# Chunk matrices interleaved with a projection, the router stage split by halves inside the output projection, and a first expert product placed ahead of the branch

**Profiler page.** The page is one execution under the profiler, slowest core; times in us unless marked ns, Lnnn a source line. Parts: engine busy times, 40 slices in busy tenths (PEclk is TensorE's granted clock), DMA queues, the critical chain, the costliest instruction groups (busy, mean ns, idle before and its releaser), DMA issues.

```text
span 1247.6 us, 14604 instructions
## 1 busy us (share of the span) xinstructions
PE 1162.5 (93%) x5623; PEld 550.3 (44%) x5623; DVE 345.3 (28%) x756; ACT 225.7 (18%) x402; POOL 56.9 (5%) x102
## 2 busy tenths in 40 slices
PE   6999799997999999899999999999999999999996
PEld 5877698652333333333333333333333333333342
DVE  1361864631222223222222222222322222222232
ACT  3233121111121111111111111111111121111123
POOL 7003700000000000000000000000000000000000
PEclk9999899988999999999999999999999999999999
DMA  9400103885999999999999999999999999999950
GB/s 325 171 1 20 41 2 150 335 319 226 423 429 429 429 428 428 429 429 429 428 428 429 429 429 429 429 429 429 429 429 429 428 427 429 428 429 429 429 234 34
DMA packets 41811, 431.99 MB, mean 346 GB/s; under 512 B 5268, under 2 KB 8664, under 8 KB 16664
## 3 DMA queue, kind: packets, MB, share of 16 engines
q1 hardware_dynamic: 41784, 431.63, 82.6%
HBM read 430.57 MB, written 1.05 MB: 346 GB/s over the span
## 4 chain that ended last, share of the span: by engine, by line
PE 56%; DMA 37%; DVE 4%; issue 1%; ACT 1%; SPq 0%; POOL 0%; DVEq 0%; ACTq 0%
PE ps L1143 52%; DMA ring<-in_w_dram 37%; DVE t L1084 1%; PE ps L1157 1%; PE ps L1558 1%; DVE ring L866 1%; PE ps L1510 1%; PE ps L1358 1%; DVE ay L1097 0%; DVE ay L1093 0%; PE ps L1568 0%; DVE ring L871 0%; DMA xb<-in_x_dram 0%; DVE ay L1089 0%; PE ps L1244 0%
## 5 line engine op out<-in xcount | busy, mean ns | idle before, releaser
L1143 PE MATMUL ps<-ring,ay 128*64 128x512 f32 x1024 | 242.3, 616 | 37.4 <-DMA ring<-in_w_dram 35.0
L1143 PE MATMUL ps<-ring,gqk 128*64 128x512 f32 x1024 | 224.6, 596 | 9.1 <-issue 5.8
L1079 DVE COPY t<-ps 128x512 f32<-128x512 f32 x32 | 22.1, 692 | 524.2 <-PE ps L1143 524.2
L1143 PEld LDWEIGHTS ps<-ring,ay 128*64 128x64 f32 x1024 | 72.6, 140 | 181.9 <-issue 136.4
L1143 PEld LDWEIGHTS ps<-ring,gqk 128*64 128x64 f32 x1024 | 78.9, 138 | 151.7 <-issue 146.1
L702 ACT ACTIVATE t<-ps 128x512 f32<-128x512 f32 x32 | 19.1, 597 | 367.0 <-PE ps L1143 367.0
L1143 PE MATMUL ps<-ring,bu 128*128 128x512 f32 (+1 forms) x224 | 83.8, 533 | 1.1 <-DVE bu L759 1.0
L1143 PE MATMUL ps<-bu,ring 128*128 128x256 f32 (+2 forms) x328 | 69.5, 374 | 1.0 <-DVE bu L757 1.0
L1143 PE MATMUL ps<-lg,gqk 128*64 128x512 f32 x256 | 61.4, 622 | 5.8 <-issue 5.8
L1143 PE MATMUL ps<-yb,ohgt 64*128 64x512 f32 x264 | 65.6, 615 | 0.1
L1143 PEld LDWEIGHTS ps<-bu,ring 128*128 128x128 f32 (+1 forms) x328 | 60.2, 191 | 11.0 <-DVE bu L757 1.4
(11 more groups left out here) (295 smaller groups left out, 921.3 us busy)
## 6 DMA issues: line engine op xcount, KB each, us to landing
ring<-in_w_dram SPq DMA_DIRECT2D x128, 2048.0 KB, 24.3
lg<-in_w_dram SPq DMA_DIRECT2D x16, 2048.0 KB, 25.9
ka<-in_w_dram SPq DMA_DIRECT2D x16, 2048.0 KB, 28.3
bu<-in_w_dram SPq DMA_DIRECT2D x16, 2048.0 KB, 29.2
bkv<-in_w_dram SPq DMA_DIRECT2D x16, 2048.0 KB, 31.2
ring<-in_w_in_dram SPq DMA_DIRECT2D x5, 2048.0 KB, 17.5
ring<-in_w_out_dram SPq DMA_DIRECT2D x1, 4096.0 KB, 12.8
ring<-in_w_ple_gate_dram SPq DMA_DIRECT2D x1, 4096.0 KB, 33.8
```

The source lines that it names most:

```text
L1079: dve.tensor_copy(HS[:, 512:1024].rearrange("p (j q) -> p j q", j=4), bank(5).rearrange("p (q j) -> p j q", j=4)).then_inc(hs1, 1)
L1143: return pe.matmul(out_, lhs, rhs, start=start, stop=stop, skip_group_check=shared)
```

**Timings so far.**

| | us |
|---|---|
| median of 3 runs | 1248.39 |
| lowest, highest | 1244.37, 1248.87 |
| the profiled execution's own time | 1249.29 |
| its span | 1247.6 |
| PE busy in the span | 1162.5 (93%) |
| DVE busy | 345.3 (28%) |
| ACT busy | 225.7 (18%) |
| POOL busy | 56.9 (5%) |

**Task.**

```python
u = rmsnorm(h, norm_mix)
proj = u @ w_in                                   # one combined input projection
y_rw = rwkv7_mix(token_shift(proj[..., :RW_COLS], shift_mu), ...)   # 8 heads x 64, done in chunks
y_gla = gla_mix(proj[..., RW_COLS:], ...)         # 4 heads, chunks of 64; uses the g columns of proj
h = h + concatenate([y_rw, y_gla], -1) @ w_out    # output projection
u = rmsnorm(h, norm_ffn)

# mixture of experts: 32 experts, top 4
logits = u @ w_router + b_router
top_v, top_i = top_k(logits, 4)
gates = softmax(top_v)
for e in range(32):                               # tokens sorted by expert in the reference
    hgl = x_e @ w1[e] + b1[e]                     # w1[e]: 1024 x 2048, 8 MB
    act = (clip(hgl[:, 1024:], -7, 7) + 1) * swish(min(hgl[:, :1024], 7), 1.702)
    out += gate_e * (act @ w2[e] + b2[e])         # w2[e]: 1024 x 1024, 4 MB
h = h + out

u = rmsnorm(h, norm_ple)
h = h + sigmoid(u @ w_ple_gate) * (p @ w_ple)
out = rmsnorm(h, norm_final)
```

**Modification.** Four things are done.

- Chunk matrices: the eight units are made in another order (`MAT_ORDER`), with the `gg` projection cut into eight pieces, one behind each unit. VectorE writes the masked matrix straight into X_ in one operation for both heads, where before it wrote TAB in two and GpSimd made X_ from it; the banks are others.
- Router: the last quarter of the output projection is done by token tile and by half, and the transposes of the residual stand between its pieces. The logits are made with the router's weights as the stationary operand, in four partial sums on 32 partitions each, which a product with a stacked identity (ID4) adds up. The top-4 selection is done for each token tile by itself, and the one-hot of expert 0 comes ahead of the gates. norm_ffn is multiplied into the router's weights once.
- The transposes of b1 stand between the two parts of the output projection, and the loads of w1 chunks that wait for a buffer there are ordered anew: (1, 1, 3) and (0, 0, 3) come before (1, 1, 1).
- TensorE's first w1 product stands ahead of the branch; the zeroing products (`open_sums`), the transposes of the gates and the branch follow it. The loop's items are cut into `w1_stage` and `w2_stage`, and the last pair of experts is written out behind the loop.

```diff
@@ -55,6 +55,9 @@
 START = 1
 GO = (5, 7)
 TOK_ORDER = (0, 1, 4, 5, 6, 7, 2, 3)
+MAT_ORDER = (2, 3, 4, 5, 6, 7, 0, 1)
+MAT_BANKS = ((4, 5), (2, 3))
+GG_ORDER = ((0, 1), (1, 1), (0, 0), (1, 0))
...
@@ -348,10 +352,13 @@
             load_w1(0, 0, 1)
             sp.wait_ge(o_ps, 1)
             sp.wait_ge(bv_ok, 1)
-            sp.dma_start(B1R[0:NE, :], b1[0]).then_inc(brow_in, 16)
+            sp.dma_start(B1R[0:NE, :], b1[0]).then_inc(b1_in, 16)
             load_w2(0, 1)
             sp.wait_ge(y_gla, 1)
             load_w1(1, 1, 0)
+            sp.wait_ge(b1_ps, 1)
+            load_w1(1, 1, 3)
+            load_w1(0, 0, 3)
             sp.wait_ge(ys_ok, 1)
             for half in range(2):
                 sp.dma_start(YS[64 * half:64 * half + NE, :], b2[0, :, 512 * half:512 * (half + 1)]).then_inc(brow_in, 16)
@@ -359,12 +366,9 @@
             sp.wait_ge(xt_ps, 2 * KC)
             load_w1(1, 1, 1)
             sp.wait_ge(wout_used, 1)
-            for c in range(2, W1C):
-                load_w1(0, 0, c)
-            sp.wait_ge(lg_ps, 1)
+            load_w1(0, 0, 2)
+            sp.wait_ge(lg_ps, 3)
             load_w1(1, 1, 2)
-            sp.wait_ge(b1_ps, 1)
-            load_w1(1, 1, 3)
...
@@ -504,10 +511,9 @@
             pool.memset(SM[:, 121:122], 0.0).then_inc(gla_el, 1)
             pool.wait_ge(gla_el, 1)
-            for u in range(8):
+            for n, u in enumerate(MAT_ORDER):
                 m2 = slice(2 * u, 2 * u + 2)
-                pool.wait_ge(mat_ok, u + 1)
-                link(pool.tensor_tensor(X_[:, m2, :], TAB[:, m2, :], D1L[:, :].unsqueeze(1).broadcast_to([P, 2, P]), ALU.mult))
+                pool.wait_ge(mat_ok, n + 1)
                 signal(pool.tensor_tensor(X_[:, m2, :], X_[:, m2, :], ID[:, :].unsqueeze(1).broadcast_to([P, 2, P]), ALU.add), x1_ok)
...
+            act.wait_ge(xt_ps, 2 * KC + 1)
+            act.activation(UT3[:, 0:4, 0:P], bank(0).rearrange("p (k w) -> p k w", k=4), ACT.Copy).then_inc(ut_a, 1)
+            act.wait_ge(scaled, 2)
+            act.activation(T34[:, 1024:1536], XB3[:, 1, 0:512], ACT.Square, accum_out=SM[:, 112:113]).then_inc(rstd_sq, 1)
+            act.wait_ge(lg_ps, 1)
+            act.activation(LP[:, 0], bank(4)[:, 0:P], ACT.Copy).then_inc(lp_ok, 1)
+            act.wait_ge(scaled, 3)
+            link(act.activation(T34[:, 1536:2048], XB3[:, 1, 512:1024], ACT.Square, accum_out=SM[:, 9:10]))
+            act.wait_ge(xt_ps, 2 * KC + 4)
+            act.activation(UT3[:, 4:6, P:2 * P], bank(3)[:, 0:256].rearrange("p (k w) -> p k w", k=2), ACT.Copy).then_inc(ut_a, 1)
+            act.wait_ge(rs_ok, 1)
+            act.activation(SM[:, 11:12], SM[:, 9:10], ACT.Sqrt, bias=SM[:, 113:114], scale=1.0 / D).then_inc(rstd_sq, 1)
+            act.wait_ge(lg_ps, 3)
+            act.activation(LP[:, 1], bank(5)[:, 0:P], ACT.Copy).then_inc(lp_ok, 1)
             for t in range(TT):
-                act.wait_ge(scaled, t + 1)
-                link(act.activation(T34[:, 1024:2048], XB3[:, t, :], ACT.Square, accum_out=SM[:, 8 + t:9 + t]))
-            act.activation(SM[:, 10:12], SM[:, 8:10], ACT.Sqrt, bias=EPS, scale=1.0 / D).then_inc(rstd_sq, 1)
-            transposed(2, "norm_ffn")
-            act.wait_ge(lg_max, 1)
-            for t in range(TT):
+                act.wait_ge(lg_max, t + 1)
                 act.activation(RT8[1][:, t, 0:NE], RT8[0][:, t, 0:NE], ACT.Exp, bias=SM[:, 100 + t:101 + t]).then_inc(lg_exp, 1)
-            act.wait_ge(gtt_ps, 1)
-            act.wait_ge(zero_ps, 2)
-            act.activation(OHGT[:, :], bank(7)[:, 0:T], ACT.Copy).then_inc(gt_ok, 1)
             act.wait_ge(gathered, 1)
             act.activation(XGR, bank(6), ACT.Copy).then_inc(xgr_ok, 1)
...
             mk1 = MK[:, :]
-            for u in range(8):
-                t, h = u // 4, u % 4
-                b0 = 4 * ((u + 1) % 2)
-                dve.wait_ge(mat_ps, u + 1)
+            for n, u in enumerate(MAT_ORDER):
+                b = MAT_BANKS[n % 2]
+                m2 = slice(2 * u, 2 * u + 2)
+                dve.wait_ge(mat_ps, n + 1)
+                if u == 0:
+                    dve.wait_ge(gg_ps, 1)
+                signal(dve.tensor_tensor(X_[:, m2, :], bank(6, 2).rearrange("p (j w) -> p j w", j=2)[:, :, 0:P],
+                                         D1L[:, :].unsqueeze(1).broadcast_to([P, 2, P]), ALU.mult), tab_ok)
                 for j in range(2):
-                    m = 8 * t + 2 * h + j
-                    signal(dve.tensor_tensor(MT[:, m, :], bank(b0 + j), mk1, ALU.mult))
-                    signal(dve.tensor_tensor(TAB[:, m, :], bank(b0 + 2 + j)[:, 0:P], SL[:, :], ALU.mult))
+                    signal(dve.tensor_tensor(MT[:, 2 * u + j, :], bank(b[j]), mk1, ALU.mult))
                 settle()
-                m2 = slice(8 * t + 2 * h, 8 * t + 2 * h + 2)
+                settle(tab_ok)
                 dve.tensor_tensor(XT_[:, m2, :], MT[:, m2, 0:P], D1U[:, :].unsqueeze(1).broadcast_to([P, 2, P]), ALU.mult).then_inc(mat_ok, 1)
+            dve.wait_ge(att_ps, 1)
+            for j in range(2):
+                signal(dve.tensor_tensor(ATT[:, :, j:GH:2, :], bank(6 + j).rearrange("p (t h w) -> p t h w", t=TT, h=2),
+                                         MK[:, P:2 * P].unsqueeze(1).unsqueeze(1).broadcast_to([P, TT, 2, P]), ALU.mult), att_ok)
             dve.wait_ge(x1_ok, 8)
             dve.wait_ge(x1t_ok, 8)
...
-            transposed(2, "norm_ffn")
-            dve.wait_ge(rstd_sq, 2)
-            link(dve.reciprocal(SM[:, 24:26], SM[:, 10:12]), rs_ok)
+            dve.wait_ge(b1_ps, 1)
+            dve.wait_ge(gvg_ok, 4)
+            link(dve.tensor_copy(B1T.rearrange("p e c g -> p g c e"), bank(2).rearrange("p (g c e) -> p g c e", g=2, c=8)), b1_ok)
+            dve.wait_ge(wout_ps, 1)
+            signal(dve.tensor_tensor(XB3[:, 0, :], bank(4, 2), XB3[:, 0, :], ALU.add), scaled)
+            dve.wait_ge(wout_ps, 2)
+            signal(dve.tensor_tensor(XB3[:, 1, 0:512], bank(6), XB3[:, 1, 0:512], ALU.add), scaled)
+            dve.wait_ge(xt_ps, 2 * KC + 2)
+            dve.tensor_copy(UT3[:, 4:8, 0:P], bank(1).rearrange("p (k w) -> p k w", k=4)).then_inc(ut_v, 1)
+            dve.wait_ge(xt_ps, 2 * KC + 3)
+            dve.tensor_copy(UH, bank(2).rearrange("p (k w) -> p k w", k=4)).then_inc(ut_v, 1)
+            dve.wait_ge(wout_used, 1)
+            signal(dve.tensor_tensor(XB3[:, 1, 512:1024], bank(7), XB3[:, 1, 512:1024], ALU.add), scaled)
+            dve.wait_ge(rstd_sq, 3)
+            signal(dve.tensor_scalar(SM[:, 113:114], SM[:, 112:113], 1.0 / D, EPS, ALU.mult, ALU.add), rs_ok)
+            signal(dve.reciprocal(SM[:, 24:25], SM[:, 10:11]))
+            dve.wait_ge(xt_ps, 2 * KC + 5)
+            dve.tensor_copy(UT3[:, 6:8, P:2 * P], bank(0)[:, 0:256].rearrange("p (k w) -> p k w", k=2)).then_inc(ut_v, 1)
             dve.wait_ge(masks, 5)
-            dve.wait_ge(lg_ps, 1)
             lg, ex, mr, ms, top = RT8[0], RT8[1], RT8[2], RT8[3], RT8[4]
-            for t in range(TT):
-                signal(dve.scalar_tensor_tensor(out=lg[:, t, 0:NE], in0=bank(6)[:, NE * t:NE * (t + 1)], scalar=SM[:, 24 + t:25 + t],
-                                                in1=BR[:, :], op0=ALU.mult, op1=ALU.add))
+            def select(t):
+                dve.wait_ge(lg_ps, 2 * t + 2)
+                link(dve.scalar_tensor_tensor(out=lg[:, t, 0:NE], in0=bank(6 + t)[:, 0:NE], scalar=SM[:, 24 + t:25 + t],
+                                              in1=BR[:, :], op0=ALU.mult, op1=ALU.add))
+                link(dve.max(top[:, t, 0:8], lg[:, t, 0:NE + 4]))
+                signal(dve.tensor_scalar(SM[:, 100 + t:101 + t], top[:, t, 0:1], -1.0, None, ALU.mult), lg_max)
+                link(dve.memset(top[:, t, 4:8], NEG))
+                link(dve.match_replace(mr[:, t, 0:NE + 4], top[:, t, 0:8], lg[:, t, 0:NE + 4], 2 * NEG))
+                signal(dve.tensor_tensor(ms[:, t, 0:NE], mr[:, t, 0:NE], lg[:, t, 0:NE], ALU.not_equal), sel_ok)
             settle()
-            for t in range(TT):
-                signal(dve.max(top[:, t, 0:8], lg[:, t, 0:NE + 4]))
-            settle()
-            link(dve.tensor_scalar(SM[:, 100:102], top[:, :, 0:1].rearrange("p t o -> p (t o)"), -1.0, None, ALU.mult), lg_max)
-            link(dve.memset(top[:, :, 4:8], NEG))
-            for t in range(TT):
-                signal(dve.match_replace(mr[:, t, 0:NE + 4], top[:, t, 0:8], lg[:, t, 0:NE + 4], 2 * NEG))
-            settle()
-            signal(dve.tensor_tensor(ms[:, :, 0:NE], mr[:, :, 0:NE], lg[:, :, 0:NE], ALU.not_equal), sel_ok)
+            select(0)
+            dve.wait_ge(rstd_sq, 4)
+            link(dve.reciprocal(SM[:, 25:26], SM[:, 11:12]), rs_ok)
+            select(1)
...
+            dve.wait_ge(pos_ps, 1)
+            pp = RT8[5]
+            link(dve.scalar_tensor_tensor(out=pp[:, :, 0:NE], in0=bank(4)[:, 0:TT * NE].rearrange("p (t e) -> p t e", t=TT),
```

(228 more changed lines are left out.)

62 lines of the change are left out of this document (26 added, 36 removed).

**Effect.** Change in run time: -0.44%.

The changed kernel takes 1242.17 us (median of 20 runs, 1237.48 to 1250.64) against 1247.74 us for the kernel before (20 runs, 1243.19 to 1249.36). The ratio is 0.9956, with a 95% interval of 0.9944 to 0.9969: about 0.4% faster. The profiled execution has a span of 1240.8 us, 6.8 us less than before. Forecast were 1227 us and a gain of 1.7%.

A forecast was written before the change was run, and what follows sets the result against it. The prediction took the refilling of expert weight buffers to bound the kernel. It summed 9 us (chunk matrices) and 13 us (router) to 22 us, less perhaps 1 us for the last pair: 1227 us, 1217 to 1239 in 8 of 10 cases.

The forecast's parts named there:

- Its ground: From about 447 us on the kernel waits for expert weights, so the end moves only as far as weight-buffer refilling moves.
- the chunk matrices: Stage between gate projection and inversion: interleaved, TensorE sets the pace at about 1.75 + 1.4 us a unit; 9 us gained.
- The router's term: Projection's end to first w1 product: first refill 19 us earlier, w2 refill about 11, about 13 us reach the end.
- the way to the first w1 product: Router chain from the output projection's end: first w1 product near 270 instead of 289.54, before the chunk matrices' 9 us.
- the way from it to the w2 product: Expert 0: branch, zeroing and gate transposes now stand between w1 and w2, so the w2 refill is only about 11 us earlier.
- 2 us more were let through to the end: Router's gain at the end: about 13 us reach it, though the w2 refill is put only about 11 us earlier.
- the strongest way to 1256 us: Queue idle until after the branch and written-out pair stalling TensorE eat both gains; slower by over 0.5% got 0.04.
- 5 us of idle time in its own sum: Between the w1 and w2 refills of expert 0 the DMA queue idles some 5 us.
- b1's transposes were listed as 2 us: Router: b1's transposes, 2 us, done earlier, as part of the new chain to a first product near 270.
- The branch was priced at 4.94 us: Router: the branch's 4.94 us of issue go behind the first w1 product, between w1 and w2 of expert 0.
- The zeroing was priced at 2 us: Expert 0: zeroing, taken as 2 us, now stands between w1 and w2 and delays the w2 refill.
- The last pair written out: End of the kernel, behind the last loads: code of the written-out last pair costs perhaps 1 us, with TensorE on the path.

**Why the prediction was wrong.**

The prediction had the sign right (faster) and the size wrong: 1227 us, a gain of 21 us, where the kernel came to 1242.17 us, a gain of 5.6 us. Its ground was right: from about 447 us on the kernel waits for weights, and the end moves as the refilling of buffers moves. Of the gains on the way there, the chunk matrices were nearly right. The router's term failed, 13 us forecast to reach the end, where the w2 refill came 0.8 us later for it: the way to the first w1 product was counted too short by 6.6 us, the way from it to the w2 product by 5 us, and 2 us more were let through to the end without a ground.

**The main cause of the outcome.** The gain is that of the chunk matrices, behind which the inversion of these matrices starts 7.6 us earlier; with the gate projection put back ahead of the units, most of the gain was gone (1246.14 us). Nothing of the router's gain reaches the end, because the branch and the zeroing products were moved in between the w1 and the w2 product of the first expert. The first w1 product starts 20.5 us earlier (269.07 for 289.54), but the way from it to the first w2 product grew from 20.6 to 34.3 us, so the first w2 refill came only 6.8 us earlier (307.20 for 313.99), and the span fell by 6.8 us; from that refill to the end pass 933.6 us in both kernels. The DMA queue, full of w1 refills until about 295 us, then ran at 64 GB/s for 13 us. The prediction had such an idle queue as the strongest way to 1256 us, and as 5 us of idle time in its own sum. Holding the first w1 refills back by 10 us changed nothing (1242.01 us); putting the early product back behind the branch made the changed kernel faster (1236.66 us); leaving the branch out gave 1231.05 us.

**Chunk matrices.** Foretold were 9 us, on the ground that TensorE would set the pace of the interleaved stage at about 1.75 + 1.4 us a unit. It did, at 3.2 us a unit, and the inversion started 7.6 us earlier. The forecast was nearly right in size, and its reason was the larger part of it: with the projection put back ahead of the units, the stage, from the transposes in front of it to the inversion, grew from 35.4 to 39.9 us, where it took 43.2 before. So the interleaving gave 4.5 us, and the cheaper masking and what else stayed gave 3.3 us, for which the prediction had no term.

**The first w1 product.** Without the chunk matrices' share it was foretold near 270 us, 19 us earlier; it came at 269.07 + 7.6 = 276.7, 12.9 us earlier. The step that failed was in walking along the new chain. The prediction gives this walk as one figure, so which of its pieces the author had too small stays open; the traces show two stretches that are longer than it left room for. First, the output projection ends later: b1's transposes were listed as 2 us taken out of the router, but they stand ahead of the projection's last part on the same chain (2.10 us at 237.09), and transposes of the residual now stand inside that part. The projection's last products end at 254.72 + 1.88 = 256.6, which is 264.2 without the chunk matrices' share, for 260.65 before: 3.5 us later, and not at the same time. Second, from there to the first w1 product pass 12.5 us, where 270 - 260.65 leaves 9.3: TensorE still waits 0.2 to 0.9 us for VectorE or ScalarE at seven places, some 4.5 us in all, and the gather runs at a lowered clock, 3.35 us where it takes 1.94 at the full one, as measured with the zeroing products put into TensorE's waits. The products themselves were not made fewer: in float32 each product of 512 columns is two matmul records, and the 13.99 us of the last part before are 32 records of 16 products, 0.87 us a product; after, the same 32 records stand there in three pieces. The Trainium skill, in "FP8 and Floating Point Precision", section "TensorE Precision Notes", says that true FP32 takes four passes through the array. By that rule a product of 512 columns is 2048 columns' time, an estimate of 0.85 us at 2.4 GHz; the trace agrees with its 0.87 us.

**From the w1 to the w2 product.** The prediction did see that the branch, the zeroing and the transposes of the gates would stand there, and put the w2 refill only about 11 us earlier for the router. Measured, it was 0.8 us later for the router (6.8 us earlier in all, less the 7.6 of the chunk matrices). Of these 11.8 us, 6.6 are the first product's lateness, told above. The other 5 are terms mis-sized in this stretch, which grew by 13.7 us where some 8.5 were allowed (19.5 less 11):

- The branch was priced at 4.94 us, the "issue" piece in the chain of the kernel before. That piece is only what was left of it behind other work; the engine's own timeline before has 5.80 us of idle time at that place. Behind the early product it is 7.87 us, since the weights that the early product sets moving are in the way: with all refills held until the branch was done, the time from the last condition to the first matmul behind the branch fell from 7.45 to 4.6 us.
- The zeroing was priced at 2 us and took 3.70. It is four products of 512 columns, eight records; at the 0.87 us a product of the output projection, 3.5 us could have been read from the trace before.
- The gather behind the branch took 3.68 us, where it takes 1.90 with the product behind the branch: it follows the 7.87 us of idle time and runs at a granted clock of 0.50, the lower of the two levels, 1.2 GHz:

```profile
296.00:300.00 4.00, 3.56 (x8) 0.78 (x8) 0.00 (x0) 0.00 (x0) 0.00 (x0) 0.50 0.06 20
```

These three are 2.9, 1.7 and 1.8 us. They add to more than 5 because the forecast had some 1.6 us for the gates' transposes and their copy, which took 0.4 us outside the idle time.

**From the w2 refill to the end.** The prediction let 13 us of the router's gain reach the end although it had the w2 refill only 11 us earlier, as if 2 us of w1 refills still under way in the old kernel had been hiding it. The kernel gave no such bonus: the refill came 6.8 us earlier and the span is 6.8 us shorter.

**The last pair written out.** One us was allowed for it; from the last expert's w1 product to the end pass 77.2 us before and 77.1 after.

On the branch the Trainium skill has a rule, in "Runtime: NRT & Kernel Launch", section "Instruction fetch mechanics": a taken branch to code outside of the window of instructions at hand forces a DMA fetch before the engine can go on. The traces agree: without the branch the idle time in this place fell from 7.87 to 1.43 us, and the time that the branch takes depends on what else the DMA engines are carrying, 7.45 us with weights under way and 4.6 us without.

**What to carry to other kernels.**

In a kernel that a stream of loads bounds, ask of an early product which buffer it frees, what the queue will want next, and when that comes free: the queue here ran dry between the w1 and the w2 refills, and all that was gained at the first buffer was lost at the second. Put a branch where little is in flight and nothing waits on the far side of it, not between two links of a chain. Price work by the engine's own timeline, records and idle time, and not by the piece of it that the chain happened to show; and fill an engine's short waits with work that has to be done anyway. Measure a stage from its own start: executions of these kernels came to the chunk matrices between 102.0 and 104.2 us, and a difference of end times alone understated the interleaving's 4.5 us as 2.75.

**What the runs showed of the hardware that was not expected.**

- The cost of a taken branch depends on the traffic: from its last condition to the first matmul behind it passed 7.45 us with weight refills filling the DMA engines (share 1.02) and 4.6 us with them held back (share 0.02 between 288 and 293 us), with the same code on TensorE in both.
- TensorE's four waits of 0.7 to 0.9 us ahead of the first w1 product, 3.3 us in sum, cost about as much again by the clock. With them left open the granted clock was 0.72 between 262 and 274 us, with zeroing products put into them 1.00, and the same gather and w1 product took 15.9 us in place of 19.0. Moving 3.7 us of work into waits brought the w2 refill forward by 7.2 us and gained 6.6 to 7.8 us (1234.33 for 1242.17, on different chips).
